# High parts of the summed weights: three of seven copies per tile pair go from GpSimd to ScalarE

**Trace summary.** One profiled execution on the slowest core, in us unless ns is written; L12 is line 12 of the kernel. 1 busy time (PEld: TensorE's weight loads), 2 busy tenths in 40 slices (PEclk: granted clock), 3 DMA queues, 4 the chain that ended last, 5 costly groups with the idle time before them and its releaser, 6 DMA issues.

```text
span 2814.9 us, 42598 instructions
## 1 busy us (share of the span) xinstructions
PE 2678.3 (95%) x16728; PEld 2058.4 (73%) x16728; DVE 1555.0 (55%) x3164; ACT 1015.3 (36%) x1921; POOL 1455.6 (52%) x917
## 2 busy tenths in 40 slices
PE   7999988989888999998999999999999999999998
PEld 5866675668666777775788777777878777776886
DVE  6988898565767555556434665343443434345323
ACT  5322412562334444444321334333333333333112
POOL 2533374034323555554543237777777777776541
PEclk8999898999999999998999999999999999999999
DMA  4101022031221111114112111111111111114211
GB/s 114 44 23 30 23 63 67 10 120 39 69 90 38 53 53 53 53 53 150 53 57 78 53 38 46 53 43 43 45 53 54 46 50 35 53 46 151 75 45 68
DMA packets 223138, 164.06 MB, mean 58 GB/s; under 512 B 26790, under 2 KB 209484, under 8 KB 222556
## 3 DMA queue, kind: packets, MB, share of 16 engines
q1 hardware_dynamic: 211724, 126.75, 15.2%
q10 hardware_dynamic: 11216, 34.59, 3.4%
HBM read 137.64 MB, written 23.67 MB: 57 GB/s over the span
## 4 chain that ended last, share of the span: by engine, by line
PE 49%; DVE 1%; issue 1%; ACT 1%; POOL 0%; DMA 0%; ACTq 0%; DVEq 0%; POOLq 0%
PE proj L1391 8%; PE proj L1393 8%; PE proj L1392 8%; PE proj L1107 5%; PE proj L1109 5%; PE proj L1108 5%; PE out L1678 3%; PE score L1639 2%; PE score L1658 1%; PE out L1108 1%; PE out L1109 1%; PE out L1107 1%; PE out L1647 0%; PE proj L1407 0%; DVE arena L2820 0%
## 5 line engine op out<-in xcount | busy, mean ns | idle before, releaser
L925 POOL TENSOR_TENSOR w_hi<-w_raw,ones 128x1024 fp32r<-128x1024 f32 x81 | 198.4, 2449 | 620.9 <-PE proj L1109 591.4
L1107 PE MATMUL proj<-act_hi,w_hi 128*128 128x512 f32 x1056 | 432.1, 409 | 11.2 <-ACT arena L2170 5.8
L1108 PE MATMUL proj<-act_lo,w_hi 128*128 128x512 f32 x1056 | 420.8, 398 | 0.0
L1109 PE MATMUL proj<-act_hi,w_lo 128*128 128x512 f32 x1056 | 420.4, 398 | 0.0
L1026 POOL TENSOR_TENSOR w_lo<-w_raw,w_hi 128x512 fp32r<-128x512 f32 x188 | 244.5, 1301 | 316.0 <-ACT w_hi L2079 274.1
L2098 ACT ACTIVATE arena<-proj 128x512 f32<-128x512 f32 x188 | 162.1, 862 | 445.9 <-PE proj L1393 445.7
L2724 DVE SCALAR_TENSOR_TENSOR arena<-proj,arena 128x512 f32<-128x512 f32 x188 | 168.5, 919 | 278.0 <-PE proj L1393 276.8
L1391 PE MATMUL proj<-act_hi,w_hi 128*128 128x512 f32 x752 | 301.7, 401 | 3.4 <-ACT arena L2109 3.2
L1393 PE MATMUL proj<-act_hi,w_lo 128*128 128x512 f32 x752 | 294.3, 391 | 0.0
L1392 PE MATMUL proj<-act_lo,w_hi 128*128 128x512 f32 x752 | 293.6, 390 | 0.0
L1107 PEld LDWEIGHTS proj<-act_hi,w_hi 128*128 128x128 f32 x1056 | 204.7, 194 | 67.2 <-issue 16.9
(11 more groups left out here) (333 smaller groups left out, 5480.5 us busy)
## 6 DMA issues: line engine op xcount, KB each, us to landing
w_raw<-dil_w_in_dram SPq DMA_DIRECT2D x140, 256.0 KB, 3.5
w_raw<-fox_w_in_dram SPq DMA_DIRECT2D x48, 256.0 KB, 3.5
w_raw<-w_in_dram SPq DMA_DIRECT2D x23, 512.0 KB, 3.7
y_scratch<-arena ACTq DMA_DIRECT2D x21, 512.0 KB, 3.0
act_lo<-y_scratch SPq DMA_DIRECT2D x21, 512.0 KB, 6.1
arena<-decay_scratch ACTq DMA_DIRECT2D x16, 512.0 KB, 5.7
hT<-x_scratch SPq DMA_DIRECT2D x2, 4096.0 KB, 19.4
w_raw<-ple_w_gate_dram SPq DMA_DIRECT2D x16, 512.0 KB, 3.7
```

Source lines behind the costliest of these rows:

```text
L925: pool.tensor_tensor(hi, raw, one.unsqueeze(1).broadcast_to([P, KB, P]), ALU.mult).then_inc(w_hi_done, 1)
L1107: pe.matmul(bank, hi, a_hi, start=first, stop=False)
L1108: pe.matmul(bank, hi, a_lo, start=False, stop=False)
L1109: return pe.matmul(bank, lo, a_hi, start=False, stop=last)
```

**Timings so far.**

| what | value |
|---|---|
| median of three runs | 2816.25 us (2811.88 to 2825.26) |
| the profiled execution's own time, its span | 2816.74 us, 2814.9 us |
| TensorE matmul busy | 2678.3 us, 95% |
| VectorE busy | 1555.0 us, 55% |
| GpSimd busy | 1455.6 us, 52% |
| ScalarE busy | 1015.3 us, 36% |
| low parts of quarters on GpSimd (L1026), out of raw quarters | 188, mean 1301 ns |
| the same, out of sums | 141, mean 1500 ns |

**Reference program.**

```python
def second_block(x, p, ...):
    h = x
    for i in range(DEPTH_2):          # i = 0: fox, i = 1: dilated
        if i % N_MIXERS == 0:
            h = h + fox_mixer(rms_norm(h, fox_norm[j]), fox_w_in[j], fox_b_f[j], fox_w_out[j])
        else:
            h = h + dilated_mixer(rms_norm(h, dil_norm[j]), dil_w_in[j], dil_w_out[j])
        h = h + (p[i] @ ple_w_up[i]) * jax.nn.sigmoid(h @ ple_w_gate[i])
    return rms_norm(h, final_norm)

def dilated_mixer(h, w_in, w_out):
    proj = h @ w_in                   # 1024 x 1024 times 1024 x 10240
    q, k, v, z = ...                  # three groups of heads, and a gate
    ...                               # windowed attention of each group, weighted by its log-denominator
    return (o * jax.nn.silu(z)) @ w_out
```

**Modification.** ScalarE makes the high parts of all seven units, in the order of the units; GpSimd makes only the four sums and the seven low parts, each low part after its high part. For units 2, 4, 5 and 6 ScalarE waits for GpSimd's sums by the semaphore `ps`, which now counts the four sums of a pair alone. Two waits of GpSimd ahead of the first pair go, since ScalarE's waits cover them.

```diff
--- before.py
+++ after.py
@@ -147,7 +147,6 @@
 SUM_COLUMNS = dict(dil=((0, 1), (2, 3), (4, 6), (5, 7), (9, 8)), fox=((0, 1), (3, 2)))
 SUM_FIRST = dict(dil=1, fox=2)
 SUM_TURNS = dict(dil=3, fox=1)
-SUM_HI_BY_ACT = (0, 1, 3, 6)
 UNITS = 7
 TILE_PAIRS = {kind: (8 - SUM_FIRST[kind]) * len(SUM_ROLES[kind]) for kind in SUM_ROLES}
 UNITS_ALL = {kind: UNITS * TILE_PAIRS[kind] for kind in SUM_ROLES}
@@ -654,7 +653,7 @@
                   tv=GL["su"], th=GL["on"], tl=GL["kd"], in0=GL["in"], in1=GL["win"], in2=GL["keep"], in3=IX["bias"])
         ST["before"] = dict(unit=4 * NT, lo=20, ahi=2 * NT, ps=5, ea=2 * NT, ed=4 * NT, x=2 * NT, xe=4 * NT, tv=66, th=4 * NT, tl=2,
                             in0=16 * 9, in1=16 * 8, in2=32, in3=16 * 8)
-        counts = dict(unit=UNITS_ALL["fox"], lo=UNITS_ALL["fox"], ahi=4 * TILE_PAIRS["fox"], ps=7 * TILE_PAIRS["fox"],
+        counts = dict(unit=UNITS_ALL["fox"], lo=UNITS_ALL["fox"], ahi=7 * TILE_PAIRS["fox"], ps=4 * TILE_PAIRS["fox"],
                       ea=4 * TILE_PAIRS["fox"], ed=5 * TILE_PAIRS["fox"], x=2 * turned_before("fox", TILE_PAIRS["fox"]),
                       xe=2 * turned_before("fox", TILE_PAIRS["fox"]), tv=8 * KB // 2 + 3 * KB // 2, th=4 * KB // 2, tl=4 * KB // 2,
                       in0=16 * TILE_PAIRS["fox"], in1=16 * TILE_PAIRS["fox"], in2=16 * TILE_PAIRS["fox"], in3=16 * TILE_PAIRS["fox"])
@@ -1025,17 +1024,9 @@
                 hi, lo = quarter(n)
                 pool.tensor_tensor(lo, raw, hi.bitcast(F32), ALU.subtract).then_inc(ST["lo"], 1)
 
-            def quarter_by_act(ST, n, raw, count):
-
-                later(pool, ST, "ahi", count)
-                quarter_lo(ST, n, raw)
-
-            def quarter_parts(ST, n, raw, count):
-
-                hi, lo = quarter(n)
-                later(pool, ST, "unit", n - 3)
-                pool.tensor_tensor(hi, raw, ones[:, :].unsqueeze(1).broadcast_to([P, KB // 2, P]), ALU.mult).then_inc(ST["ps"], 1)
-                later(pool, ST, "ps", count)
+            def quarter_by_act(ST, n, raw):
+
+                later(pool, ST, "ahi", n + 1)
                 quarter_lo(ST, n, raw)
 
             def tile_pair(kind, m):
@@ -1043,28 +1034,25 @@
                 ST, n = SUM[kind], UNITS * m
                 x11, x12, x22, x21 = (raw_quarter[x] for x in (0, 1, 3, 4))
                 s1, s2 = w_sum[kind]
-                quarter_by_act(ST, n, x11, 4 * m + 1)
-                quarter_by_act(ST, n + 1, x12, 4 * m + 2)
+                quarter_by_act(ST, n, x11)
+                quarter_by_act(ST, n + 1, x12)
                 later(pool, ST, f"in{2}", 16 * (m + 1))
                 later(pool, ST, f"in{3}", 16 * (m + 1))
                 later(pool, ST, "lo", n)
                 pool.tensor_tensor(s1, x21, x22, ALU.add).then_inc(ST["ps"], 1)
-                later(pool, ST, "ps", 7 * m + 1)
+                later(pool, ST, "ps", 4 * m + 1)
                 pool.tensor_tensor(s2, s1, x11, ALU.subtract).then_inc(ST["ps"], 1)
                 pool.tensor_tensor(x21, x11, x21, ALU.subtract).then_inc(ST["ps"], 1)
-                later(pool, ST, "ps", 7 * m + 2)
-                if m == 0:
-                    pool.wait_ge(pass_done[1], C_FOX + 10 if kind == "fox" else C_DIL + 12)
-                    if kind == "fox":
-                        pool.wait_ge(pass_done[0], C_FOX + 10)
-                quarter_parts(ST, n + 2, s2, 7 * m + 4)
+                later(pool, ST, "ps", 4 * m + 2)
+                quarter_by_act(ST, n + 2, s2)
                 later(pool, ST, "lo", n + 3)
                 pool.tensor_tensor(s2, x12, s2, ALU.subtract).then_inc(ST["ps"], 1)
-                quarter_by_act(ST, n + 3, x22, 4 * m + 3)
-                quarter_parts(ST, n + 4, x21, 7 * m + 6)
-                later(pool, ST, "ps", 7 * m + 5)
-                quarter_parts(ST, n + 5, s2, 7 * m + 7)
-                quarter_by_act(ST, n + 6, s1, 4 * m + 4)
+                quarter_by_act(ST, n + 3, x22)
+                later(pool, ST, "ps", 4 * m + 3)
+                quarter_by_act(ST, n + 4, x21)
+                later(pool, ST, "ps", 4 * m + 4)
+                quarter_by_act(ST, n + 5, s2)
+                quarter_by_act(ST, n + 6, s1)
 
             last = slot_passes()
             pool.wait_ge(ones_in, 16)
@@ -2061,12 +2049,12 @@
 
             def quarter_hi(kind, n):
 
-                if n >= UNITS_ALL[kind] or n % UNITS not in SUM_HI_BY_ACT:
+                if n >= UNITS_ALL[kind]:
                     return
                 ST, m_, j = SUM[kind], n // UNITS, n % UNITS
-                if j == 6:
-                    later(act, ST, "ps", 7 * m_ + 1)
-                    raw = w_sum[kind][0]
+                if j in (2, 4, 5, 6):
+                    later(act, ST, "ps", 4 * m_ + {2: 2, 4: 3, 5: 4, 6: 1}[j])
+                    raw = {2: w_sum[kind][1], 4: raw_quarter[4], 5: w_sum[kind][1], 6: w_sum[kind][0]}[j]
                 else:
                     later(act, ST, f"in{j}", 16 * (m_ + 1))
                     raw = raw_quarter[j]
```

**Forecast.** TensorE was taken as the bound, with GpSimd's 183 us less and ScalarE's 89 us more off the path that sets the end and stage starts 1 or 2 us either way: 2816 us, no change that counts, range 2807 to 2827 us.

**After the run.** About level: a run takes 0.20% more time than it did.

The kernel became slower by 0.2%: 2818.89 us (median of 20 runs) against 2814.34 us (20 runs of the kernel before), ratio 1.0020 with a 95% interval of 1.0012 to 1.0028. That lies inside the predicted range and within 0.5%, but it is a loss clear of noise, of about 4.6 us, where no change that counts was forecast.

A forecast was written before the change was run, and what follows sets the result against it.

The forecast's parts named there:

- TensorE sets the pace: Dilated projections: TensorE busy 298.51 of 300 us, about 1.5 us per 300 us to win; faster GpSimd or ScalarE shortens no matmuls.
- the hold inside a pair: Steady dilated pair: ScalarE held about 1.9 us for GpSimd's second sum, copy made by about 1738.0, next eviction due 1738.24.
- the strongest way to the other side: All 47 pairs: late ScalarE makes TensorE wait 0.6 us each, 28 us, about 2844 us; slower by over 0.5%: chance 0.12.
- At each stage's start the sums may cost or save 1 or 2 us: Start of each stage: waiting for GpSimd's sums was put at 1 or 2 us, either lost or saved.

**Why the prediction was wrong.**

**The main cause.** At the start of the dilated stage ScalarE's instructions stand in this order: the high parts (rounded copies of weight quarters) of the first four units, then the first exponential of the attention. Before the change these high parts were three, of raw weights, and all at hand. The change puts among them the high part of the second sum, which GpSimd makes only after two low parts and another sum. ScalarE waited 4.71 us there, the exponential behind it began 4.52 us after its input was ready, and TensorE's wait for that exponential went from 1.9 to 6.3 us. Behind the gap TensorE's matmuls ran at the lower clock (granted 0.50 from 1689.2 to 1693.6), which cost 2.2 us more; 1.1 us came back, since TensorE, being later, no longer waited there for GpSimd's low parts (the remainders of the quarters). That makes 5.5 us in the trace, and the measured loss is 4.6 us at the median, with an interval of about 3.4 to 7.9 us. Shown from both sides: the kernel before with this one wait added, and no copy moved, was slower by 0.31% (0.19 to 0.42%) and lost 5.5 us at that spot; the changed kernel with the third and fourth of these high parts put behind the exponential lost nothing there and was at 1.0008 of before (0.9999 to 1.0017).

**What was right: TensorE sets the pace, and relief elsewhere is worth nothing.** 186 us of GpSimd's work went, and TensorE's busy time from 2200 to 2500 us stayed at 298.51 us. Over the 860 us of the steady dilated stage the traces before and after the change keep step within 0.1 us.

**What was right: the hold inside a pair.** It was forecast that ScalarE is held for the second sum in every pair, makes the copy by 1738.0 and is free for the eviction due at 1738.24. The trace shows the copy ending at 1738.03 and the eviction on time. The hold was longer than forecast, 3.11 us and not 1.9 us, since ScalarE asked for the sum earlier; its end is set by GpSimd's chain, and that was right. From 1640 to 2500 us ScalarE's waits of this kind add up to 117 us in 33 places, and only the first of them cost TensorE anything; with the late high parts put back in order at both stage starts, all the other pairs kept these waits and the kernel took 2812.43 us against 2819.38 us for the change on the same chip. A loss of 0.6 us in each pair, named as the strongest way to the other side, did not happen.

**The step that failed: "At each stage's start the sums may cost or save 1 or 2 us."** The hold inside a steady pair was worked out row by row. The start got a lump of either sign, so that the sum had nothing for it, without a look at what stood behind the high parts there. It cost 5.5 us. In a steady pair an eviction comes next, and TensorE has units of its own to go on with; at the start the exponential comes next, and the next instructions in TensorE's order are the transposes that need it. The trace of the kernel before had the rows for it. GpSimd's first low part starts 0.77 us after ScalarE's first high part, two low parts take 2.50 us and each sum 1.3 us, so by them the second sum is out about 0.8 + 2.5 + 2 x 1.3 = 5.9 us after ScalarE's first high part starts, the copy of it and the next one end 1.2 us later, and the exponential, whose table load before began 2.6 us after that start (1688.37 less 1685.77), would begin at about 7.1 us: 4.5 us late. It began at 7.02 us (1687.12 less 1680.10). The slow matmuls behind the longer gap, 2.2 us, and the 1.1 us that came back would still have been missing.

**What stays open.** In fox's opening ScalarE waits 5.0 us for the same sum, ahead of copies for which VectorE waits. TensorE's wait there grew from 6.49 to 7.38 us, and its next wait shrank from 4.83 to between 3.1 and 3.4 us. From fox's first pair to the dilated stage the two traces of the change lost 0.5 and 0.6 us against the trace before, and that of the kernel before with the wait added in the dilated stage alone lost 1.5 us, so no share of fox in the loss shows. Putting the third and fourth high part behind those copies in fox's opening, and behind the exponential at the dilated start, went with a time of 0.9993 of before (0.9984 to 1.0002), in place of 1.0008 (0.9999 to 1.0017) with the dilated start alone put back. These two were not timed side by side, their intervals overlap, and over that same stretch their traces differ by only 0.4 us; whether that move gains anything is not settled.

**What to carry to other kernels.**

A copy moved to an idle engine takes its wait along. Look in that engine's instruction order for what stands behind the copy, at the first round and the last as well as in the steady state: the same hold of a few us is free behind an eviction with slack and costs nearly its full length, and the slower matmuls behind the gap on top, ahead of the one instruction that the busiest engine waits for. If a steady state keeps step to a tenth of a us, look for the loss at the edges, by setting the start times of the same instructions in both traces against each other.

**What the runs showed of the hardware beyond that.**

VectorE's subtraction of two tiles of 128x512, four of them at the dilated start, took these times (min/median/max ns), before and after:

```profile
L3046 DVE TENSOR_TENSOR act_lo<-arena,act_hi x4: 1251/1773/1779, 1690.9 to 1695.5; 128x512 fp32r<-128x512 f32 x4
```

```profile
L3034 DVE TENSOR_TENSOR act_lo<-arena,act_hi x4: 677/678/1819, 1689.7 to 1692.6; 128x512 fp32r<-128x512 f32 x4
```

Before, GpSimd worked through the whole stretch, and its own operations of 1.29 us took up to 1.75 us:

```profile
1690.34 1.29 POOL L1053 TENSOR_TENSOR arena<-arena,w_raw 128x512 f32<-128x512 f32 x1
1691.59 1.75 POOL L1054 TENSOR_TENSOR w_raw<-w_raw 128x512 f32<-128x512 f32 x1
```

After, GpSimd went idle at 1690.94, and the three subtractions that follow took 0.68 us in place of 1.77. The second trace of the changed kernel shows the same 0.68 us, and in the two kernels whose third and fourth high parts stand behind the exponential, where GpSimd works on, they took 1.24 to 1.79 us. The Trainium skill names such a contention in "SBUF — State Buffer", section "Who interferes with whom": a VectorE instruction with two inputs in SBUF contends with a GpSimd instruction that reads SBUF. Both rows fit; no run here sets this cause apart from others. In the trace before, both engines stretched; after, the one subtraction beside which GpSimd worked took 1.82 us, and GpSimd's operation beside it 1.27 us.

The other thing is the price of a gap on TensorE at such a place. Behind an idle stretch of 6.29 us the granted clock was 0.50 for the first 4.4 us of work, with matmuls 0.43 us apart in place of 0.23, and 1.00 behind one of 1.87 us. The slow stretch cost 2.2 us in the changed kernel, 2.4 us in its second trace, and 2.7 us in the kernel before with the wait added.
